# State-space stage of a hybrid decoder trunk: direct sines for the chunk turns, earlier sample states, waits per four groups, and unread products ahead of two TensorE waits

### What is the reference?

```python
def s5_mixer(u, h0_re, h0_im, lam_re, lam_im, log_step, b_re, b_im, c_re, c_im, d_skip, w_glu):
    ...
    dt = jnp.exp(log_step.astype(f32))[:, None]
    mag = jnp.exp(lam_re * dt)
    ang = lam_im * dt
    abar_re = mag * jnp.cos(ang)
    abar_im = mag * jnp.sin(ang)
    ...
    bu_re = jnp.einsum('blgc,gpc->blgp', ug, bb_re)
    bu_im = jnp.einsum('blgc,gpc->blgp', ug, bb_im)
    bu_re = bu_re.at[:, 0].add(abar_re * h0_re - abar_im * h0_im)
    bu_im = bu_im.at[:, 0].add(abar_re * h0_im + abar_im * h0_re)
    ...
    _, _, h_re, h_im = lax.associative_scan(combine, (a_re, a_im, bu_re, bu_im), axis=1)
    y = (jnp.einsum('gcp,blgp->blgc', c_re.astype(f32), h_re)
         - jnp.einsum('gcp,blgp->blgc', c_im.astype(f32), h_im)).reshape(bt, L, S5_WIDTH)
    y = y + d_skip.astype(f32) * uf
    g = jax.nn.gelu(y)
    out = g * jax.nn.sigmoid(g @ w_glu.astype(f32))
```

### Which lines change?

- The turns are computed directly: VectorE multiplies the angle by the chunk's number (a new input `jvec`, 0 to 127), brings it into range, and ScalarE makes the sine and, from the squared sine of the half angle, the cosine. These lie in `turn` the other way round.
- The decayed sample states are computed before the first quarter, and only their addition stays behind the second.
- The wait for `h_ready` in the outputs is per four pairs instead of per trio, and stands behind the Toeplitz product.
- The Toeplitz rows are moved per parity, those of parity 0 all by SyncE as soon as their lags are there.
- TensorE makes unread products with the identity, 512 columns each: four ahead of the wait for `v_t`, five ahead of the wait for `toep`.
- In the first MLP the `in_odd` blocks are prepared two in the first group and five in each of the next six, instead of eight and four.
- The consumers of `s5_in`, `turn` and `toep_in` are adapted to this.

```diff
@@ -42,7 +42,7 @@
 FIRST_BLOCK, FIRST_UNIT, FIRST_SPLIT = {}, {}, {}
 AHEAD = "in_odd"
 AHEAD_BLOCKS = 32
-AHEAD_AFTER = {4: 2, 5: 2, 6: 2, 7: 2}
+AHEAD_AFTER = (1, 2, 4, 5, 7)
 LOG_FLOOR = 1e-30
 LOG_EXP_SET = 6
 ROUND = 1.5 * 2.0 ** 23
@@ -199,29 +199,31 @@
             sp_at_loads(sp)
             for b in range(2):
                 load(n0 + b, n0 + b, b)
-            toep_rows(sp, range(4))
+            toep_rows(sp, 0, range(CH))
+            toep_rows(sp, 1, range(4))
             sp_k_outs(sp)
             sp_g(sp)
             n0 = FIRST_BLOCK["mlp0"]
             with sp.Fori(FIRST_BLOCK["out_even"] // 2 + 1, n0 // 2) as i:
                 for b in range(2):
                     load(i * 2 + b, i * 2 + b, b)
-            e = 0
             for j in range(8):
                 load(n0 + j, n0 + j, j % 2)
-                for _ in range(AHEAD_AFTER.get(j, 0)):
-                    if e == 0:
+                if j >= 6:
+                    if j == 6:
                         sp.wait_ge(x_parked, 16 * KC)
-                    ahead_in(e, e % 2)
-                    if e:
-                        ahead_out(e - 1, (e - 1) % 2)
-                    e += 1
-            with sp.Fori(1, GROUPS - 1) as g:
-                for j in range(8):
-                    load(g * 8 + (n0 + j), g * 8 + (n0 + j), j % 2)
-                    if j % 2:
-                        ahead_in(g * 4 + (4 + j // 2), (j // 2) % 2)
-                        ahead_out(g * 4 + (3 + j // 2), (j // 2 + 1) % 2)
+                    ahead_in(j - 6, j - 6)
+                    if j == 7:
+                        ahead_out(0, 0)
+            with sp.Fori(0, (GROUPS - 2) // 2) as pair:
+                e = 2
+                for half in range(2):
+                    for j in range(8):
+                        load(pair * 16 + (n0 + 8 + 8 * half + j), pair * 16 + (n0 + 8 + 8 * half + j), j % 2)
+                        if j in AHEAD_AFTER:
+                            ahead_in(pair * 10 + e, e % 2)
+                            ahead_out(pair * 10 + (e - 1), (e - 1) % 2)
+                            e += 1
             ahead_out(AHEAD_BLOCKS - 1, 1)
             for j in range(8):
                 n = (GROUPS - 1) * 8 + n0 + j
@@ -290,17 +292,23 @@
                         for j in (6, 7):
                             block_of(GROUPS - 1, j, HID, spare(j - 6))
 
-                    e = 0
                     for j in range(8):
                         block_of(0, j, (-3, -2)[j] if j < 2 else None)
-                        for _ in range(AHEAD_AFTER.get(j, 0) if name == "mlp0" else 0):
-                            pool_ahead(pool, e, e % 2, 16 * (e // 2 + 1))
-                            e += 1
-                    with pool.Fori(1, GROUPS - 1) as g:
-                        for j in range(8):
-                            block_of(g, j)
-                            if name == "mlp0" and j % 2:
-                                pool_ahead(pool, g * 4 + (4 + j // 2), (j // 2) % 2, g * 32 + 16 * (3 + j // 4))
+                        if name == "mlp0" and j >= 6:
+                            pool_ahead(pool, j - 6, j - 6, 16)
+                    if name == "mlp0":
+                        with pool.Fori(0, (GROUPS - 2) // 2) as pair:
+                            e = 2
+                            for half in range(2):
+                                for j in range(8):
+                                    block_of(pair * 2 + (1 + half), j)
+                                    if j in AHEAD_AFTER:
+                                        pool_ahead(pool, pair * 10 + e, e % 2, pair * 80 + 16 * (e // 2 + 1))
+                                        e += 1
+                    else:
+                        with pool.Fori(1, GROUPS - 1) as g:
+                            for j in range(8):
+                                block_of(g, j)
                     last_group()
                 else:
                     per = nu // nb
@@ -813,8 +821,7 @@
         cos_ = at("cos_", [P, NPOW, GP], s1 + 8768)
         sm = at("sm", [P, 12, GP], s1 + 9856)
         assert s1 + 9856 + 768 <= R1 + 118272
-        rest = at("rest", [P, GP * NCH // 2], s1 + 192)
-        assert 192 + GP * NCH * 2 <= 4288 + 192
+        jvec = at("jvec", [P, NCH], R1 + 116224)
         A0 = A_HI
         toep = at("toep", [P, 2, GP, P], A0)
         h_st = at("h_st", [P, 2, GP, NU + 1], A0 + 16384)
...
@@ -945,31 +953,18 @@
             tt(in_st[:, 1], in_st[:, 1], pn, ALU.add)
             yield
 
-            c.after(); c(dve.memset(turn[:, 0, :, 0:1], 1.0))
-            c.after(); c(dve.memset(turn[:, 1, :, 0:1], 0.0))
-            c.after(); c(dve.tensor_copy(sm[:, 8], cos_[:, CH]))
-            c.after(); c(dve.tensor_copy(sm[:, 9], sin_[:, CH]))
-            n = 1
-            while n < NCH:
-                wr, wi = bc(sm[:, 8], 2, n), bc(sm[:, 9], 2, n)
-                old = [turn[:, r, :, 0:n] for r in range(2)]
-                new = [turn[:, r, :, n:2 * n] for r in range(2)]
-                tp = rest[:, 0:GP * n].rearrange("p (i j) -> p i j", i=GP)
-                tt(new[0], old[0], wr, ALU.mult)
-                tt(tp, old[1], wi, ALU.mult)
-                tt(new[0], new[0], tp, ALU.subtract)
-                tt(new[1], old[0], wi, ALU.mult)
-                tt(tp, old[1], wr, ALU.mult)
-                tt(new[1], new[1], tp, ALU.add, prepared if 2 * n == NCH else None)
-                if 2 * n < NCH:
-                    tt(sm[:, 10], sm[:, 8], sm[:, 8], ALU.mult)
-                    tt(sm[:, 11], sm[:, 9], sm[:, 9], ALU.mult)
-                    tt(sm[:, 9], sm[:, 8], sm[:, 9], ALU.mult)
-                    c.after(); c(TS(sm[:, 9], sm[:, 9], 2.0, None, ALU.mult))
-                    tt(sm[:, 8], sm[:, 10], sm[:, 11], ALU.subtract)
-                n *= 2
-                if n in (8, 32, 64):
-                    yield
+            half_turns, quotient = turn[:, 0], turn[:, 1]
+            tt(half_turns, bc(ang[:, CH], 2, NCH), bc(jvec[:], 1, GP), ALU.mult)
+            c.after(); c(TS(quotient, half_turns, 1 / (2 * math.pi), ROUND, ALU.mult, ALU.add))
+            c.after(); c(TS(quotient, quotient, -ROUND, None, ALU.add))
+            c.after(); c(STT(half_turns, quotient, -TWO_PI[0], half_turns, ALU.mult, ALU.add))
+            yield
+            for part in TWO_PI[1:]:
+                c.after(); c(STT(half_turns, quotient, -part, half_turns, ALU.mult, ALU.add))
+            c.after(); c(TS(half_turns, half_turns, PI_BELOW, -PI_BELOW, ALU.min, ALU.max), angles_ready)
+            yield
+            dve.wait_ge(turn_sines, 3)
+            c.after(); c(TS(turn[:, 1], turn[:, 1], -2.0, 1.0, ALU.mult, ALU.add), prepared)
 
         def chunked(ap):
 
...
@@ -1022,7 +1017,24 @@
             act.wait_ge(s5_act, 2)
             act.activation(rho[:], rho[:], ACT.Exp).then_inc(sines_ready, 1)
 
+        def act_rotations(act):
+
+            act.wait_ge(angles_ready, 1)
+            act.activation(turn[:, 1], turn[:, 0], ACT.Sin, scale=0.5).then_inc(turn_sines, 1)
+            act.wait_ge(turn_sines, 1)
+            act.activation(turn[:, 0], turn[:, 0], ACT.Sin).then_inc(turn_sines, 1)
+            act.activation(turn[:, 1], turn[:, 1], ACT.Square).then_inc(turn_sines, 1)
+
         def pe_s5(pe):
+
+            def hold_clock(bank, n):
+                for _ in range(n):
+                    pe.matmul(ps[:, bank, 0:512], ident[:], out_st[:, 0].rearrange("p i k c -> p (i k c)")[:, 0:512],
+                              start=True, stop=True)
+
+            pe.wait_ge(in_evac, LOOKBACK + 9)
+            pe.wait_ge(angles_ready, 1)
+            hold_clock(6, 4)
             pe.wait_ge(in_evac, LOOKBACK + 10)
 
             for r in range(2):
@@ -1057,7 +1069,6 @@
 
             def trio_out(g):
                 last = min(3 * g + 3, GP)
-                pe.wait_ge(h_ready, (last - 1) // 4 + 1)
                 if g >= 2:
                     pe.wait_ge(y_read, 2 * (g - 1))
                 elif g == 1:
@@ -1067,6 +1078,8 @@
                         rows = slice(par * 64, par * 64 + 64)
                         out = ps[:, 4 + 2 * (g % 2) + par, (i - 3 * g) * NU:(i - 3 * g + 1) * NU]
                         pe.matmul(out, toep[:, par, i], u_c[:, 2 * i + par], start=True, stop=False)
+                        if i % 4 == 0:
+                            pe.wait_ge(h_ready, i // 4 + 1)
                         for r in range(2):
                             mm = pe.matmul(out, out_st[rows, r, i, 1:L].rearrange("p k c -> p (k c)"),
                                            h_st[rows, r, i, 0:NU], start=False, stop=(r == 1))
@@ -1086,7 +1099,8 @@
             mm.then_inc(vs_done, 1)
             quarter_in(2)
             quarter_in(3)
-            pe.wait_ge(toep_in, 16 * CH)
+            hold_clock(6, 5)
+            pe.wait_ge(toep_in, 16 * 2 * CH)
             pe.wait_ge(h0_placed, 1)
             for g in range(TRIOS):
                 trio_out(g)
...
@@ -1125,21 +1139,24 @@
```

(32 more changed lines are left out.)

### What did one profiled run look like?

How to read it: one execution, slowest core, us unless ns; L and a number is a source line. 1 busy time by engine, 2 the same in 40 slices (tenths; PEclk the granted TensorE clock), 3 DMA queues, 4 the chain that set the end, 5 groups by cost and what they waited for, 6 DMA issues and landing times.

```text
span 2848.5 us, 40634 instructions
## 1 busy us (share of the span) xinstructions
PE 2705.5 (95%) x16567; PEld 2580.2 (91%) x16567; DVE 1305.9 (46%) x1570; ACT 640.2 (22%) x944; POOL 986.4 (35%) x414
## 2 busy tenths in 40 slices
PE   8979889989999999999999999977999999999997
PEld 6966579989999999999999999966999999999997
DVE  4983653512222222255667666666362222222226
ACT  4000541400100011034334443333140011001102
POOL 2532235375656666520000000010524444443442
PEclk9985799999999999999999999988999999999998
DMA  4332012353322223313111212111101111111111
GB/s 142 101 79 71 1 61 75 118 209 111 118 110 110 110 110 114 146 45 144 68 61 69 75 62 75 66 56 64 65 23 45 45 51 44 44 44 44 45 52 69
DMA packets 88993, 223.82 MB, mean 79 GB/s; under 512 B 22887, under 2 KB 38280, under 8 KB 88728
## 3 DMA queue, kind: packets, MB, share of 16 engines
q1 hardware_dynamic: 69280, 178.82, 17.8%
q10 hardware_dynamic: 19592, 43.32, 4.1%
HBM read 163.34 MB, written 58.74 MB: 78 GB/s over the span
## 4 chain that ended last, share of the span: by engine, by line
PE 67%; DVE 7%; ACT 3%; issue 2%; DMA 0%; POOL 0%; DVEq 0%; SPq 0%; ACTq 0%; POOLq 0%
PE ps L335 42%; PE ps L344 6%; PE ps L1706 6%; PE ps L1767 3%; DVE lev L1833 2%; ACT lev L1960 2%; PE ps L415 2%; PE ps L448 1%; PE ps L462 1%; DVE ck L1833 1%; PE ps L1807 1%; DVE cum L1833 1%; DVE raw L1833 1%; PE ps L1801 1%; PE ps L1786 1%
## 5 line engine op out<-in xcount | busy, mean ns | idle before, releaser
L257 POOL TENSOR_TENSOR w_hi<-w_raw,ones 128x1024 fp32r<-128x1024 f32 x148 | 362.0, 2446 | 1641.4 <-PE ps L335 691.5
L335 PE MATMUL ps<-a_hi,w_hi 128*128 128x352 f32 x1896 | 614.8, 324 | 12.0 <-POOL w_lo L259 9.6
L335 PE MATMUL ps<-a_hi,w_lo 128*128 128x352 f32 x1896 | 614.0, 324 | 0.0
L335 PE MATMUL ps<-a_lo,w_hi 128*128 128x352 f32 x1896 | 611.5, 322 | 0.0
L259 POOL TENSOR_TENSOR w_lo<-w_raw,w_hi 128x1024 fp32r<-128x1024 f32 x148 | 374.6, 2531 | 11.6
L335 PEld LDWEIGHTS ps<-a_hi,w_hi 128*128 128x128 f32 x1896 | 357.6, 189 | 13.9 <-issue 6.9
L335 PEld LDWEIGHTS ps<-a_hi,w_lo 128*128 128x128 f32 x1896 | 359.5, 190 | 0.0
L335 PEld LDWEIGHTS ps<-a_lo,w_hi 128*128 128x128 f32 x1896 | 359.1, 189 | 0.0
L335 PE MATMUL ps<-h_hi,w_hi 128*128 128x352 f32 x1056 | 343.2, 325 | 5.1 <-POOL w_lo L259 5.0
L708 ACT ACTIVATE sq<-ssq 128x1056 f32<-128x1056 f32 x64 | 69.7, 1089 | 1230.0 <-DVE ssq L673 1230.0
L335 PE MATMUL ps<-h_hi,w_lo 128*128 128x352 f32 x1056 | 341.3, 323 | 0.0
(11 more groups left out here) (289 smaller groups left out, 4385.6 us busy)
## 6 DMA issues: line engine op xcount, KB each, us to landing
w_raw<-w SPq DMA_DIRECT2D x156, 512.0 KB, 3.5
p_raw<-w SPq DMA_DIRECT2D x32, 512.0 KB, 4.7
w_hi_scratch<-p_hi SPq DMA_DIRECT2D x32, 512.0 KB, 2.7
w_lo_scratch<-p_lo SPq DMA_DIRECT2D x32, 512.0 KB, 3.5
w_hi<-w_hi_scratch SPq DMA_DIRECT2D x32, 512.0 KB, 4.0
w_lo<-w_lo_scratch SPq DMA_DIRECT2D x32, 512.0 KB, 4.9
x_scratch<-x ACTq DMA_DIRECT2D x16, 528.0 KB, 3.0
x<-x_scratch ACTq DMA_DIRECT2D x16, 528.0 KB, 7.7
```

Source lines behind the costliest of these rows:

```text
L257: pool.tensor_tensor(hi, whole, bc(ones[:, 0:P], 1, KC), ALU.mult).then_inc(hi_made, 1)
L335: mm = pe.matmul(tiles[:, t], wt[:, b, w], at_[:, k, cols], start=(n == 0 and i == 0), stop=(n == len(ks) - 1 and i == 2))
```

### How fast was the old version?

| | before |
|---|---|
| device time, median of 3 (us) | 2847.99 (2847.94 to 2849.89) |
| profiled execution's own time (us) | 2850.3 |
| its span (us) | 2848.5 |
| TensorE busy | 2705.5 us, 95% |
| VectorE busy | 1305.9 us, 46% |
| GpSimd busy | 986.4 us, 35% |
| TensorE idle ahead of the products of a_hi and w_hi, line 335 | 12.0 us, 9.6 us of it for w_lo of GpSimd |
| granted TensorE clock, mean | 0.96 |

### What was expected?

TensorE was taken to bound the kernel, paying twice for state-space waits between 160 and 280 us. Outputs 36, attention 4 and in_odd preparation 3 us off 2848 gave 2805 us; 2806 us was predicted, between 2792 and 2834 us.

### Faster or slower?

The kernel now needs 1.4% less time.

| | before | changed |
|---|---|---|
| device time, median of 4 (us) | 2848.94 (2847.94 to 2857.31) | 2813.61 |
| ratio to before | | 0.9862, 95% interval 0.9833 to 0.9891 |
| span of the profiled execution (us) | 2848.5 | 2811.3 |
| granted TensorE clock, mean | 0.96 | 0.969 |

The changed kernel is 31 to 48 us faster by the interval. Three of its four executions took 2806.91 to 2814.09 us; the fourth was disturbed, at 3358.02 us and a granted clock of 0.736, and is left out of the ratio, which compares means.

A forecast was written before the change was run, and what follows sets the result against it.

The forecast's parts named there:

- The schedule of the preparations: First MLP: more even in_odd weight preparation touches the 12.0 us idle ahead of the line 335 products, mostly w_lo; 3 us.
- Five unread products carry the full clock through the outputs: State-space outputs: full clock held over the toep wait, about 34 us needed, end near 238 instead of 274 us; 36 us gained.
- its second case: State-space outputs: clock falls anyway in short waits for third and fourth states; only 10 us and small terms stay, about 2832 us.
- The outputs start near 201 us: State-space stage: Toeplitz rows of one parity start about 9 us earlier, so outputs start near 201 instead of 211 us.
- the 6 us of the forecast: State-space stage: v_t copy directly follows the last projection; with four unread products ahead, transposes come about 6 us earlier.
- The last state near 230 us: State-space scans: sample products leave the place between second and third scans; last state near 230 us, from 243 us.
- 4 us more in attention: Attention's first products, at half clock before, gain back some 4 us more.
- The direct sines free VectorE's path: State-space stage: 1024-element turn products, about 1.23 us each, give way to angle arithmetic and two sines on idle ScalarE.
- The clock falls after the wait for the Toeplitz rows: Kernel before, state-space stage: after the 8.6 us wait the clock falls from 1.00 to 0.87, then 0.50, through the outputs.
- The case for a slower kernel: Unread products and sines delay transposes, clock falls anyhow, five preparations starve TensorE in the MLP; about 2856 us, slower 0.02.

### Why was the prediction right on the time and wrong on the way to it?

2806 us was predicted, between 2792 and 2834 us, and 2813.61 us was measured. Two of its terms missed, by 12 to 18 us each and in opposite directions, and nearly cancelled. That the sum came out so close is luck.

**The main cause of the measured gain is two things of about equal size.** One is the schedule of the `in_odd` preparations: put alone on the kernel before, it gave 2830.3 against 2850.2 us, a ratio of 0.9933, and made the first MLP group take 85.1 us instead of 100.6 us. The other is the state-space stage, 18.3 us at the first MLP unit (517.2 against 535.6 us). With all unread products taken out of the changed kernel that unit came at 527.8 us, so 10.6 us of the 18.3 us are theirs, and 7.8 us the earlier work's; the time was then 2825.4 us, a ratio of 0.9933 against 0.9862 with them.

- **The schedule of the preparations, counted as 3 us: wrong, 15 us.** The page of the kernel before put 12.0 us of idle time on the products of `a_hi` and `w_hi`, 9.6 us of it for `w_lo` of GpSimd, and the prediction let the change touch a part of that. A second row of that page, shown below these points, had 5.0 us more for `w_lo`. The waits for `w_lo` in the first MLP group alone were 11.1 us and became 1.2 us. At and behind two of them the granted clock was 0.68, 0.55 and 0.77 in windows of 5 us, so that the 9.9 us of waits were paid with 14.8 us. A block left GpSimd every 15.8 us there, where TensorE needed one in about 11.5 us; that could have been read ahead of the result.
- **Five unread products carry the full clock through the outputs, which end near 238 us: the step that failed.** They carried it over the wait for the Toeplitz rows, and the first half of the outputs took 17.3 us at 1.00. Then TensorE waited 2.4 us for the third states, the clock fell to 0.50, and the second half took 30.4 us. The outputs ended at 255.9 us: 18.2 us gained, not 36. With three unread products ahead of each of the last two state waits the clock stayed at 1.00, the outputs ended at 242.7 us and the kernel took 2802.4 us. The prediction had this in its second case (the clock falls in the short waits for the states), but valued it at 10 us of gain in the stage, as if the full clock would be lost from the start. Its other size was right: at full clock throughout, the outputs took 40.1 us, of which the six added products are some 5 us, and 34 us were forecast.
- **The outputs start near 201 us: 205.4 us.** The wait for `v_t` did go (10.4 to 1.4 us), and the transposes began at 163.2 instead of 169.2 us, the 6 us of the forecast. That this came out whole is luck too: in the two other kernels with the same code up to there the wait was 3.8 us and the transposes began at 165.2 and 165.3 us. Then the clock fell to 0.50 at about 171 us and the lags of parity 0 took 11.5 us instead of 7.3 us, which gave 4 us back. The five unread products themselves ran from 201.0 to 205.4 us.
- **The last state near 230 us: 236.5 us.** The sample products did leave their place, and earlier on they cost 1.9 us instead of 7.9 us. But the third states' products and scans on VectorE then ran beside GpSimd and took 11.0 us (206.0 to 217.0 us) instead of 8.0 us (215.5 to 223.5 us), which gave back 3 us that the forecast had at nothing; and the slow lags moved the whole chain by the same 4 us.
- **4 us more in attention: nothing.** From the last copy of the outputs to the first MLP unit it was 261.5 us before and 261.3 us in the changed kernel; its first products still ran at half clock. The term was too large as well: where the clock was at 1.00 when attention began, with the six added products, the same stretch took 260.7 us.
- **The direct sines free VectorE's path: right, but without a gain in time that was shown.** With the turns made by doubling again and all else as changed, the wait for `v_t` was 6.4 us and the last state came 9.9 us later, the outputs ended 5.7 us later, and the time was 0.9882 of before, not to be told from 0.9862.
- **The clock falls after the wait for the Toeplitz rows:** in the kernel before it fell within that wait, at about 207 us of 202.7 to 211.3 us. This changes nothing in the sum.
- The case for a slower kernel, near 2856 us with five preparations in a group starving TensorE, was not seen: after the first group TensorE was busy 99.99 of each 100 us from 600 to 1200 us.

```profile
L335 PE MATMUL ps<-h_hi,w_hi 128*128 128x352 f32 x1056 | 343.2, 325 | 5.1 <-POOL w_lo L259 5.0
```

By the profiles the sum is: 18.3 us at the first MLP unit, 14.8 us in its first group, 0.7 us lost in the other groups, and 4.7 us in layer 1, which the change does not touch and which varied by 11 us over eight profiles; together 37.2 us, the difference of the spans.

### What carries over to other kernels?

A wait costs its own length and the half-speed work behind it, so price it from the windows that follow it, and look at short waits in the middle of a stage too: here the half of the outputs ahead of a wait of 2.4 us took 17.3 us and the half behind it 30.4 us. When a helper engine does extra work beside a weight stream, compare its period per block with the consumer's, group by group, and not the engine's busy share over the whole stage (GpSimd was 35% busy over the span). And take marks ahead of a part that varies by itself, as they show differences that medians hide; but a mark of one profile carries that execution's luck, here 3 to 4 us by where the clock happened to fall.

### What did the runs show of the hardware?

- **A busy TensorE does not always get its clock back.** In the kernel before it was busy 10.00 of every 10 us from 220 to 270 us at 0.50, and in the changed one from 230 to 260 us; in the changed kernel it came back to 1.00 at about 185 us, in the middle of the lags and chunk inputs, with TensorE no busier than in the outputs. The Trainium skill ("TensorE: Matmul & The Clock Gate", section "Part 1: The HAM clock gate") has it that idle time throttles the clock and sustained activity releases it. Most falls in these traces agree, as they come in or just behind a wait; the 50 us without a release do not, and neither does a fall to 0.50 at 208 us in the kernel with the turns by doubling, where TensorE had waited for nothing since 177 us. The measurement decides.
- **The same code meets the fall in different places.** Two kernels without the first four unread products, with and without the later five, have the same code up to the outputs, and both waited 7.3 us for `v_t`. In the one the clock came back at about 171 us and the lags of parity 0 took 7.3 us; in the other it came back at about 167 us, fell again at about 175 us, and they took 11.4 us. Such a difference moved the later marks by some 3 to 4 us.
- **VectorE's sample products took 1307 ns each (median) beside GpSimd's state products and 292 ns alone**, the same instruction on 128x128 elements. By the Trainium skill ("SBUF — State Buffer", section "Who interferes with whom") an instruction of VectorE with two SBUF inputs contends with one of GpSimd that reads SBUF; the trace agrees. In its old place this work took 7.9 us, in the new one 1.9 us.
- **Which of the two engines began first decided who paid.** The scaling of `turn` ahead of `v_t` met GpSimd's split of a weight block. In the changed kernel VectorE began 0.4 us ahead and took 1.40 us, and GpSimd's instruction took 3.22 us; in the kernel without the five later unread products GpSimd began 0.2 us ahead and took 2.34 us, and VectorE's took 3.25 us. The three other kernels with this instruction look like the second: it began last and took 3.20 to 3.40 us. The copy of `v_t` behind it started at 161.9 us in the changed kernel and at 163.9 us in the other, which is most of the difference between their waits for it, 1.4 and 3.8 us. The changed kernel first:

```profile
160.57 1.40 DVE L967 TENSOR_SCALAR turn<-turn 128x2048 f32<-128x2048 f32 x1 [4.56 <-ACT turn L1026]
160.97 3.22 POOL L261 TENSOR_TENSOR w_lo<-w_raw,w_hi 128x1024 fp32r<-128x1024 f32 x1
```

```profile
160.72 3.25 DVE L967 TENSOR_SCALAR turn<-turn 128x2048 f32<-128x2048 f32 x1 [4.56 <-ACT turn L1026]
160.54 2.34 POOL L261 TENSOR_TENSOR w_lo<-w_raw,w_hi 128x1024 fp32r<-128x1024 f32 x1
```
